# The last two groups' down projections accumulated in one bank

**Profile.** How to read it: one execution, slowest core, us unless ns; L and a number is a source line. 1 busy time by engine, 2 the same in 40 slices (tenths; PEclk the granted TensorE clock), 3 DMA queues, 4 the chain that set the end, 5 groups by cost and what they waited for, 6 DMA issues and landing times.

```text
span 2070.3 us, 37913 instructions; the slowest of 8 cores (2043.8 to 2070.3 us)
## 1 busy us (share of the span) xinstructions
PE 1869.8 (90%) x14808; PEld 1105.3 (53%) x14808; DVE 771.2 (37%) x1556; ACT 472.5 (23%) x744; POOL 191.2 (9%) x246
## 2 busy tenths in 40 slices
PE   2789999999997875898799999999999999999995
PEld 1455767767754543777455454444545454544442
DVE  2352344344345365123311423325150514334158
ACT  2363444444444442002300000000000000000004
POOL 1112121121111000100000000000000000000000
PEclk9889999999999996999799999999999999999998
DMA  9865866477386225980463452643543544625204
GB/s 195 172 192 61 94 72 72 58 77 77 49 82 61 29 31 182 173 106 1 82 82 45 78 80 44 82 72 52 82 66 57 82 56 68 82 48 75 42 1 183
DMA packets 265252, 167.74 MB, mean 81 GB/s; under 512 B 125537, under 2 KB 253985, under 8 KB 260200
## 3 DMA queue, kind: packets, MB, share of 16 engines
q0 software_dynamic: 240144, 114.06, 44.5%
q1 hardware_dynamic: 24936, 51.26, 7.5%
HBM read 257.89 MB, written 21.45 MB: 135 GB/s over the span
## 4 chain that ended last, share of the span: by engine, by line
PE 79%; DVE 7%; DMA 5%; issue 4%; ACT 3%; DVEq 0%; POOL 0%; SPq 0%; another core or an unknown queue 0%; ACTq 0%; POOLq 0%
PE score L829 17%; PE score L832 17%; PE bank L848 16%; PE bank L595 5%; PE bank L799 3%; PE bank L608 3%; PE score L799 3%; PE bank L723 3%; DMA xs<-xin 2%; PE bank L579 2%; PE bank L502 2%; PE score L681 2%; PE bank L750 2%; PE score L502 2%; DMA wo<-w_out 1%
## 5 line engine op out<-in xcount | busy, mean ns | idle before, releaser
L829 PE MATMUL score<-n2T,wgu 128*128 128x512 bf16 (+1 forms) x2112 | 367.5, 327 | 1.5 <-DVE n2T L1315 1.3
L832 PE MATMUL score<-n2T,wgu 128*128 128x512 bf16 (+1 forms) x2112 | 364.7, 326 | 0.0
L848 PE MATMUL bank<-wd,actT 128*128 128x512 bf16 x1584 | 344.3, 379 | 11.0 <-DVE hres L1369 7.3
L1345 DVE TENSOR_TENSOR actT<-score,sgt 128x512 bf16<-128x512 f32 x132 | 73.7, 558 | 622.0 <-ACT sgt L1028 622.0
L1369 DVE TENSOR_TENSOR hres<-bank,hres 128x512 f32<-128x512 f32 x396 | 271.8, 691 | 69.1 <-PE bank L848 68.6
L829 PEld LDWEIGHTS score<-n2T,wgu 128*128 128x128 bf16 x2112 | 178.9, 98 | 176.1 <-issue 5.7
L1028 ACT ACTIVATE sgt<-score 128x512 f32<-128x512 f32 x132 | 64.7, 490 | 902.9 <-PE score L832 902.9
L832 PEld LDWEIGHTS score<-n2T,wgu 128*128 128x128 bf16 x2112 | 179.0, 98 | 166.0
L848 PEld LDWEIGHTS bank<-wd,actT 128*128 128x128 bf16 x1584 | 153.8, 98 | 198.2 <-issue 14.7
L945 ACT ACTIVATE pt<-score,cols 128x1024 bf16<-128x1024 f32 x128 | 141.6, 1112 | 208.9 <-PE score L681 102.0
L723 PE MATMUL bank<-kv,pt 128*128 128x129 bf16 x1024 | 80.1, 221 | 27.2 <-ACT pt L945 13.0
(11 more groups left out here) (255 smaller groups left out, 1705.4 us busy)
## 6 DMA issues: line engine op xcount, KB each, us to landing
wgu<-w_gate POOLq DMA_DIRECT2D x22, 1024.0 KB, 9.5
wgu<-w_up POOLq DMA_DIRECT2D x22, 1024.0 KB, 13.7
wd<-w_down POOLq DMA_DIRECT2D x11, 2048.0 KB, 13.0
xs<-xin SPq DMA_DIRECT2D x17, 1024.0 KB, 8.3
w<-w_in POOLq DMA_DIRECT2D x26, 512.0 KB, 8.1
y<-hres SPq DMA_DIRECT2D x9, 1024.0 KB, 3.9
ktm<-ck POOLq DMA_DIRECT2D x16, 512.0 KB, 6.5
vc<-cv POOLq DMA_DIRECT2D x16, 512.0 KB, 8.6
```

The source lines that it names most:

```text
L829: mm = pe.matmul(bkf(bA)[:, 0:n], lhsT=wgu[pair % 2][:, c, 0, sub * 128:(sub + 1) * 128], rhs=n2T[:, c, c0:c0 + n], start=(c == 0), stop=( ...
L832: mm = pe.matmul(bkf(bB)[:, 0:n], lhsT=wgu[pair % 2][:, c, 1, sub * 128:(sub + 1) * 128], rhs=n2T[:, c, c0:c0 + n], start=(c == 0), stop=( ...
L848: mm = pe.matmul(bkf(b), lhsT=actT[g % 2][:, i, tt * 128:(tt + 1) * 128], rhs=wd[g % 2][:, i, cb * 512:(cb + 1) * 512], start=(i == 0), st ...
L1345: dve.tensor_tensor(out=actT[g % 2][:, i, c0:c0 + n], in0=bkf(b)[:, 0:n], in1=sgt[k[0] % 2][:, 0:n], op=ALU.mult).then_inc(free[b], 1)
```

**Timings so far.**

- median of 3 runs: 2070.93 us
- profiled execution, slowest core (5): 2070.3 us
- the other cores in it: 2043.8 to 2064.8 us
- PE busy: 1869.8 us (90%)
- DVE busy: 771.2 us (37%)
- ACT busy: 472.5 us (23%)
- L848, matmuls of `down`: 344.3 us, x1584
- L1369, additions to `hres`: 271.8 us, x396, 691 ns each

**Task.**

```python
D_MODEL = 2048
D_FF = -(-8 * D_MODEL // (3 * 256)) * 256      # 5632

def _swiglu(h, g_ffn, w_gate, w_up, w_down):
    n = _rmsnorm(h, g_ffn)
    return h + (jax.nn.silu(n @ w_gate) * (n @ w_up)) @ w_down
...
y_prompt = _rmsnorm(h_p[:, N_META:], g_final)
y_sample = _rmsnorm(h_s, g_final)
```

**Patch.**

`down(9)` and `down(10)` become one pass, `last_downs`: for each row tile and column block eight matmuls, four of each group, go into one bank, and VectorE adds that once. TensorE waits at its start for all activations of both groups. VectorE's program has 36 additions fewer, and each addition of the last pass is ordered behind the one of group 8 (`NG - 3`). ScalarE's first Square of a row tile waits for the second column block's addition in place of the fourth's.

```diff
--- before.py
+++ after.py
@@ -849,11 +849,28 @@
                     mm.then_inc(full[b], 1)
             wd_last[g] = ("d", g, 8, 3)
 
+        def last_downs():
+            for g in (NG - 2, NG - 1):
+                pe.wait_ge(d_wd[g % 2], 16 * (g // 2 + 1))
+                for i in range(4):
+                    for t in range(3):
+                        pe.wait_ge(*gone[("up", 4 * g + i, t)])
+            for tt in range(9):
+                for cb in range(4):
+                    b, v = take(("d", NG - 1, tt, cb), 4 + rd[0] % 4)
+                    rd[0] += 1
+                    wait_all(v)
+                    for x in range(8):
+                        g, i = NG - 2 + x // 4, x % 4
+                        mm = pe.matmul(bkf(b), lhsT=actT[g % 2][:, i, tt * 128:(tt + 1) * 128], rhs=wd[g % 2][:, i, cb * 512:(cb + 1) * 512], start=(x == 0), stop=(x == 7))
+                    mm.then_inc(full[b], 1)
+
         gate_up(0)
-        for g in range(1, NG):
+        for g in range(1, NG - 1):
             gate_up(g)
             down(g - 1)
-        down(NG - 1)
+        gate_up(NG - 1)
+        last_downs()
 
 
     def act_program():
@@ -1031,9 +1048,10 @@
 
         def squares(tt):
             cc = C_SSQ + 3 * (NT + 9 + tt)
-            act.wait_ge(*gone[("d", NG - 1, tt, 3)])
+            act.wait_ge(*gone[("d", NG - 1, tt, 1)])
             act.activation(out=junkH[:, :], in_=hres[:, tt, 0:1024], func=AF.Square, accum_out=cols[:, cc:cc + 1]).then_inc(s_fsq, 1)
             act.wait_ge(s_fsq, 2 * tt + 1)
+            act.wait_ge(*gone[("d", NG - 1, tt, 3)])
             act.activation(out=junkH[:, :], in_=hres[:, tt, 1024:2048], func=AF.Square, accum_out=cols[:, cc + 1:cc + 2]).then_inc(s_fsq, 1)
 
         def root(tt):
@@ -1364,7 +1382,7 @@
                     b, nf = use[("d", g, tt, cb)]
                     dve.wait_ge(full[b], nf)
                     if g:
-                        dve.wait_ge(*gone[("d", g - 1, tt, cb)])
+                        dve.wait_ge(*gone[("d", g - 1 if g < NG - 1 else NG - 3, tt, cb)])
                     hv = hres[:, tt, cb * 512:(cb + 1) * 512]
                     dve.tensor_tensor(out=hv, in0=bkf(b), in1=hv, op=ALU.add).then_inc(free[b], 1)
                 if g == NG - 1:
```

**Predicted.** TensorE was to bound the joint pass: start about 1985.4, 62.4 us of matmuls, last addition ending at 2048.8 instead of 2058.3, the 12.0 us behind it unchanged. So 2070.93 - 9.5 = 2061.4 us, range 2058.0 to 2065.0.

**Effect.** The edit hardly moved the run time (-0.45%).

The kernel took 2062.22 us (median of 20 runs) against 2070.99 us for the kernel before (also 20 runs). The ratio is 0.9955, 95% interval 0.9941 to 0.9970: 9.3 us less, between 6.2 and 12.2. The medians include executions in which one die was granted a lower clock and which took up to 2370.51 us; the ratio leaves these out.

What follows compares the result with a forecast made beforehand.

Steps and rivals of the forecast that it cites:

- letting TensorE bound the joint pass: In the merged last down projections, a row tile gives TensorE 6.93 us of work against about 5.2 us on VectorE.
- The start of the pass: Ahead of the joint projection, TensorE waits for group 10's last activations and starts at about 1985.4 instead of 1984.72.
- 0.33 was taken: At the end of the joint pass, an addition starts about 0.33 us behind its bank's last matmul and takes 0.69 us.
- 62.4 was taken: In the joint pass, TensorE's 288 matmuls at 0.2167 us each take 62.4 us and end at 2047.8.
- The 12.0 us behind the last addition: After the last addition, three scalings in VectorE's order and the last store stay as they are, 12.0 us.
- the earlier Square: On ScalarE in the last stretch, it only helps ScalarE, which isn't last there; no gain was counted.
- The way to no gain: The wait ahead of the joint projection could leave TensorE at the lower clock: about 2081 us; slower given 0.02.
- The 20 us of work at the lower clock: In the joint projection, 20 us of work stretched to 40 us at 0.50 clock would cost 20 us.

**Why the prediction was right.**

Times are told here by the stretch from the start of ScalarE's last SiLU, which lies just ahead of the last down projections in both kernels, to the end of the span.

**The main cause.** Before, VectorE set the pace in the last group's down projections: four additions and a scaling of 2.35 us, 5.05 us a row tile, against 3.47 us of matmuls (16 of the 192 that took 41.61 us). TensorE waited five times for a drained bank, 7.3 us in all, and at the end VectorE was 3.1 us behind it (from 2055.17, the end of TensorE's last matmuls, to 2058.26, the end of the last addition):

```profile
2051.56 3.61 PE L848 MATMUL bank<-wd,actT 128*128 128x512 bf16 x16 [1.44 <-DVE hres L1369]
```

With both groups in one pass, a tile gives TensorE 6.92 us (62.32 / 9) against 5.3 us on VectorE (1.28 + 0.69 + 0.69 for four additions, 0.14 + 0.15 + 2.35 for the norm), and TensorE runs through 288 matmuls with no gap. The stretch fell from 85.8 to 76.8 us. That VectorE's scaling was the limit was shown without any joint accumulation: the kernel before, with six scalings cut to 128 of 2048 columns (the rest left unscaled), took 2058.95 us, ratio 0.9951, and its stretch fell to 75.4 us on the slowest core. That the saved additions matter was shown by keeping the joint order by row tile, but with a bank for each group's sum and both additions: the stretch took 82.9 us, against 76.8 with one addition. So of the 9.0 us, 2.9 come with the order alone, its later start paid, and 6.1 with adding once. These 6.1 are not all VectorE's work. Six tiles at about 7.66 us of VectorE's own work against 6.92 us of TensorE's make 4.4 us, an estimate from that run's additions and scalings. The rest fits waits of the two engines for each other: added apart, a bank holds four matmuls in place of eight, so four banks cover half as much of TensorE's time. No run changed one without the other.

**The pace and the sum.** The prediction forecast 9.5 us of gain and 2061.4 us, by letting TensorE bound the joint pass. It was 9.0 us in the trace and 2062.22 us in the runs, whose interval for the gain is 6.2 to 12.2 us; that the whole time came out within 1 us of the forecast is in part luck, as its interval is far wider. Counted from the start of the last SiLU, the last addition ended 73.73 us later before and 64.78 us after. With the narrow scalings in the kernel before it ended 63.4 us later: VectorE's pace had cost 10.3 us, and the later start of the pass gave 1.4 us back (1.59 us behind the SiLU against 0.19 before); 10.3 - 1.4 = 8.9.

The Trainium skill, in Perfetto Trace Analysis, section Optimization Strategy, says that where the busiest engine changes over time, interleaving such stretches can help; this case's traces agree: interleaving alone, with both additions kept, gave 2.9 us. The same section of the Trainium skill says that a gap that repeats can mean too few buffers for the next tile. Here the gap of 1.44 us went away with the same four banks once the scaling was short, so the gap came from VectorE, which drains the banks, and not from their number.

**The step that failed.** The start of the pass was mis-sized. The prediction had TensorE start at about 1985.4 us by the clock of the trace before, 0.87 us behind the last SiLU's start, from the multiplication's end and a hand-over. It started 1.59 us behind it, 0.72 us late. Most of that, 0.60 us, is the row of 24 waits for activations that TensorE works off: with three of them left the start came 0.99 us behind the SiLU. Two smaller terms went the other way: the last addition begins 0.18 us behind the last matmul's recorded end (2042.45 to 2042.63 us) where 0.33 was taken, and the matmuls took 62.32 us where 62.4 was taken. The predicted end, unrounded, was 9.44 us ahead of the old one; 9.44 - 0.72 + 0.15 + 0.08 = 8.95 us, which is 73.73 - 64.78.

**What held.** The 12.0 us behind the last addition stayed, as forecast (12.04 before, 11.98 after, on the slowest cores). The prediction put the earlier Square at nothing because ScalarE isn't last there. That is so within the pass: without the earlier Square the last addition ended at the same 64.78 us. Behind the pass it isn't quite so: the last scaling started 5.76 us behind that addition in place of 5.56, and the stretch took 76.8 to 76.9 us in place of 76.7 to 76.8. That is about 0.1 of the 9.0 us. The way to no gain, TensorE left at the lower clock by the wait ahead of the pass, didn't come about: the granted clock was 1.00 from 1975 to 2040 us, across 1.75 us of idleness. The 20 us of work at the lower clock with which this way was priced are from no row, and no run shows such a stretch here.

**What to carry to other kernels.**

Where a last stage loads a second job onto the engine that drains the banks, compare the two engines per tile in that stage alone: over the whole kernel VectorE was 37% busy and TensorE 90%, and yet for the last group VectorE set the pace. Merging two accumulations helped twice here, by fewer drains and by more matmuls to hide the other job under; it cost a later start of the merged pass, 1.4 us, 0.6 of them the row of waits. When the gain is below a per cent and the cores vary by tens of microseconds, measure it in the trace from an event just ahead of the change to the end, on every core.

**What the runs showed that was not expected.**

A row of waits was not free on TensorE, though the activations of all but the last were there by 1978.2 us, 1.9 us before it began: 24 in place of 3 ahead of the pass put its start off by 0.6 us, shown in the chain only as "issue". How that divides over the single waits wasn't measured.

With the joint order, but each group's sums added apart (four banks, eight sums a tile), a tile took 7.89 us where VectorE's work had been reckoned at 7.5 and TensorE's at 6.9. The last sum of a tile waits for a bank that the scaling had held back, and so the last addition waits for it, some 0.23 us by an estimate from that run's timeline.

The earlier Square, put at nothing beforehand, let the last scaling start 0.2 us earlier.
